# The causal masking of the first two attention chunks as an affine selection on GpSimd

### What does this kernel compute?

```python
# x: (8, 2048, 1024); 8 heads of 64, blocks of 256 keys, top-3 past blocks
z = x @ w_in                     # q, k, v | pool | gates
q, k = apply_rope(...), apply_rope(...)
...
s_own = jnp.einsum('bhqd,bhkd->bhqk', qf, k_own)
causal = (own * MOBA_BLOCK + key_off)[None, :] <= qpos[:, None]
s_own = jnp.where(causal, s_own, NEG)
p = jax.nn.softmax(jnp.concatenate([s_sel, s_own], axis=-1), axis=-1)
...                              # y_attn; pooling branch; gated merge; LayerNorm
...                              # conv FFN (d_ff 2816); LayerNorm
```

### What was edited?

For the chunks 0 and 1 the step `tri` belongs to GpSimd, which writes 0 where the key (partition) is past the query (column) by an affine selection in place; a semaphore of its own, `cut_early`, tells TensorE. For the chunks 2 and 3 it stays on VectorE. The place of the step in the list does not change.

```diff
+    early = [i for kind, *a in steps if kind == "tri" for i in a if ITEMS[i][0] < 2]
+    late = [i for kind, *a in steps if kind == "tri" for i in a if ITEMS[i][0] >= 2]
...
                 if p == b:
-                    at.wait_ge(tri_done, nTRI[("tri", i)])
+                    if c < 2:
+                        at.wait_ge(cut_early, early.index(i) + 1)
+                    else:
+                        at.wait_ge(tri_done, late.index(i) + 1)
...
-            elif kind == "tri":
+            elif kind == "tri" and ITEMS[a[0]][0] >= 2:
                 i, = a
                 pt = PT[i % 6]
                 dg = bcast(pt[:, 0:128], [[256, 2], [1, 128]])
...
+            elif kind == "tri" and ITEMS[a[0]][0] < 2:
+                i, = a
+                dg = bcast(PT[i % 6][:, 0:128], [[256, 2], [1, 128]])
+                at.wait_ge(exp_done, i + 1)
+                e.affine_select(out=dg, in_=dg, pattern=[[0, 2], [1, 128]], base=0, channel_multiplier=-1,
+                                compare_op=ALU.is_ge, fill=0.0).then_inc(cut_early, 1)
```

More of the change, by code:

```diff
@@ L585, in build_program @@
     dn_added, dn_stat, dn_var, dn_inv, dn_scaled, fin_step = sem("dn_added"), sem("dn_stat"), sem("dn_var"), sem("dn_inv"), sem("dn_scaled"), sem("fin_step")
-    mhalf_set, roped, fir_step, mixed, pow_done, biased = sem("mhalf_set"), sem("roped"), sem("fir_step"), sem("mixed"), sem("pow_done"), sem("biased")
+    mhalf_set, roped, fir_step, mixed, pow_done, biased, cut_early = sem("mhalf_set"), sem("roped"), sem("fir_step"), sem("mixed"), sem("pow_done"), sem("biased"), sem("cut_early")
     plan = order_of_tiles()
@@ L592, in build_program @@
     nU, nV, nPM, nACC, nPV = plan.count("u"), plan.count("v"), plan.count("pm"), plan.count("acc"), plan.count("pv")
-    nKM, nTRI, nSUB = plan.count("kmean"), plan.count("tri"), plan.count("psub")
+    nKM, nSUB = plan.count("kmean"), plan.count("psub")
+    early = [i for kind, *a in steps if kind == "tri" for i in a if ITEMS[i][0] < 2]
+    late = [i for kind, *a in steps if kind == "tri" for i in a if ITEMS[i][0] >= 2]
     nSIG, nM, nMIX = plan.count("sig"), plan.count("m"), plan.count("mix")
```

### What does the profiler show before the change?

How to read it: one execution, slowest core, us unless ns; L and a number is a source line. 1 busy time by engine, 2 the same in 40 slices (tenths; PEclk the granted TensorE clock), 3 DMA queues, 4 the chain that set the end, 5 groups by cost and what they waited for, 6 DMA issues and landing times.

```text
span 967.2 us, 16301 instructions; the slowest of 8 cores (959.7 to 967.2 us)
## 1 busy us (share of the span) xinstructions
PE 928.9 (96%) x5014; PEld 474.3 (49%) x5014; DVE 585.3 (61%) x1055; ACT 458.8 (47%) x839; POOL 227.3 (23%) x233
## 2 busy tenths in 40 slices
PE   3998999999999998999999999999999999999997
PEld 1454554666666653444444444444444444444443
DVE  6849755564433332666468787863767666664756
ACT  2265677677777741345544555650004555553000
POOL 5634546211111121445213231310000000000000
PEclk9999999999999999999999999999999999999998
DMA  9962200531112259474456655598325544440221
GB/s 143 180 130 57 55 1 25 89 67 37 34 34 52 48 130 165 126 182 118 131 112 152 138 111 109 108 221 140 131 88 153 87 77 77 78 75 2 98 98 66
DMA packets 30964, 94.91 MB, mean 98 GB/s; under 512 B 4880, under 2 KB 8336, under 8 KB 30240
## 3 DMA queue, kind: packets, MB, share of 16 engines
q0 software_dynamic: 12688, 52.70, 32.2%
q1 hardware_dynamic: 18192, 41.17, 13.3%
HBM read 125.11 MB, written 16.78 MB: 147 GB/s over the span
## 4 chain that ended last, share of the span: by engine, by line
PE 81%; DVE 6%; DMA 5%; issue 4%; POOL 1%; ACT 1%; SPq 0%; DVEq 0%; ACTq 0%; POOLq 0%
PE ps L857 27%; PE ps L877 16%; PE ps L816 9%; PE ps L837 5%; PE ps L708 4%; DMA wout<-wout 3%; PE ps L775 3%; PE ps L827 2%; PE ps L822 2%; PE ps L803 2%; PE ps L780 2%; PE ps L804 2%; PE ps L719 2%; PE ps L730 2%; DMA wqk<-wqk 2%
## 5 line engine op out<-in xcount | busy, mean ns | idle before, releaser
L857 PE MATMUL ps<-x1T,wgu 128*128 128x512 bf16 x1408 | 310.8, 379 | 3.7 <-DVE hT L1209 3.7
L857 PEld LDWEIGHTS ps<-x1T,wgu 128*128 128x128 bf16 x1408 | 137.1, 98 | 170.7 <-issue 7.6
L954 ACT ACTIVATE PT<-ps 128x512 bf16<-128x512 f32 (+1 forms) x288 | 154.1, 572 | 84.1 <-PE ps L780 59.1
L816 PE MATMUL ps<-xT,wm 128*128 128x512 bf16 x512 | 126.7, 380 | 0.0
L1199 DVE SCALAR_TENSOR_TENSOR cbuf<-abuf,small,cbuf 128x512 f32<-128x512 f32 x88 | 66.0, 750 | 89.4 <-ACT cbuf L999 89.2
L996 ACT ACTIVATE abuf<-ps 128x512 f32<-128x512 f32 x88 | 52.4, 595 | 110.7 <-PE ps L857 107.5
L1373 POOL DMA_DIRECT2D wgu<-wgu x44 | 24.0, 546 | 292.6 <-PE ps L857 292.2
L1202 DVE SCALAR_TENSOR_TENSOR cbuf<-abuf,small,cbuf 128x512 f32<-128x512 f32 x88 | 79.4, 902 | 9.2
L1349 POOL TENSOR_TENSOR mix<-m,m 128x512 bf16<-128x512 f32 x32 | 41.6, 1300 | 180.7 <-DVE m L1151 180.7
L775 PE MATMUL ps<-q,k 72*128 72x256 bf16 x288 | 79.0, 275 | 2.2 <-DMA q<-bT 2.1
L877 PE MATMUL ps<-wda,hT 128*128 128x512 bf16 (+1 forms) x363 | 80.6, 373 | 0.0
(11 more groups left out here) (148 smaller groups left out, 1228.1 us busy)
## 6 DMA issues: line engine op xcount, KB each, us to landing
wgu<-wgu POOLq DMA_DIRECT2D x44, 512.0 KB, 5.3
wm<-wm POOLq DMA_DIRECT2D x16, 768.0 KB, 8.2
xres<-x SPq DMA_DIRECT2D x16, 512.0 KB, 5.2
x1s<-row SPq DMA_DIRECT2D x16, 512.0 KB, 3.0
row<-x1s SPq DMA_DIRECT2D x16, 512.0 KB, 4.8
out<-row SPq DMA_DIRECT2D x32, 256.0 KB, 2.0
wda<-wd POOLq DMA_DIRECT2D x5, 512.0 KB, 7.0
wdb<-wd POOLq DMA_DIRECT2D x3, 768.0 KB, 20.4
```

The costliest lines, as they stand in the source:

```text
L816: m = e.matmul(out[:, :], wm[w][:, 8 * q + dt, :], xc[c][:, dt, :], start=dt == 0, stop=dt == 7)
L857: m = e.matmul(out[:, :], wgu[n % 3][:, k, dt, :], x1T[half][:, dt, c * 512:(c + 1) * 512], start=dt == 0, stop=dt == 7)
L954: e.activation(out=PT[i % 6][:, 0:n], in_=ps[i % 2][:, 0:n], func=AF.Exp, scale=0.125).then_inc(exp_done, 1)
```

### How fast was the old version?

| | |
|---|---|
| time, median of 3 (range) | 964.87 us (964.7 to 965.79) |
| profiled execution, its own time | 968.75 us |
| its span on the slowest core | 967.2 us |
| TensorE matmul busy | 928.9 us (96%) |
| VectorE busy | 585.3 us (61%) |
| ScalarE busy | 458.8 us (47%) |
| GpSimd busy | 227.3 us (23%) |

### What was predicted before the run?

TensorE was taken as the nominal bound, though not full at 60 to 100 us. A gain of 3.5 us less 1.3 us of new waits gave about -2.3 us, so 962.6 us, range 958.5 to 968.5.

### Faster or slower?

Change in run time: +0.34%.

| | kernel before | with the change |
|---|---|---|
| time, median of 3 and of 5 (range) | 964.87 us (964.7 to 965.79) | 968.85 us (968.23 to 969.07) |
| ratio to the kernel before | 1 | 1.0034 (95% interval 1.0023 to 1.0046) |
| span of the profiled execution's slowest core | 967.2 us (core 0) | 967.3 us (core 3) |
| VectorE / GpSimd busy, same cores | 585.3 / 227.3 us | 572.7 / 239.6 us |

The kernel is slower by 0.34%, some 3.3 us (2.2 to 4.4 by the interval; the two medians of the table lie 4.0 us apart). Some executions of these kernels are longer (1043.77 us once for the kernel before, with a granted clock of 0.90 to 0.93 on the four cores of one die); the ratios leave such executions out, the medians of the experiments do not.

The account below looks back on a forecast made before the run.

Parts of the forecast that it names:

- I put 1 to 1.5 us of new TensorE waits: First two chunks: selections queue in order behind up to four window-sum additions on GpSimd; 1 to 1.5 us set against the gain.
- In an engine about half idle: GpSimd, to take 32 selections, 18 us in all, was said to be about half idle but to work in order.
- The gain, 3.5 of the 4.6 us that TensorE was idle at 60 to 100 us: With 32 maskings off VectorE, 3.5 us of TensorE's 4.6 us idle time at 60 to 100 us come back.
- The freed time: VectorE loses 32 of 64 maskings in the first two chunks, freeing at least 32 x 0.29 = 9.4 us.
- The selection's cost, "0.55 us": One GpSimd selection touching 256 columns, estimated from its 512-column subtraction of 1106 ns: 0.55 us, 18 us in all.
- The strongest other way, 969.5 us: Selections of 1 us or more behind window sums and rotary additions; half stall TensorE 0.5 us each, 8 us; slower: 0.30.
- The gain should reach the end: Nothing after 165 us has fixed timing, so the predicted gain of about 2.3 us should last to the kernel's end.

### Why was the prediction wrong?

The prediction was 962.6 us, faster by 2.3 (its own sum, -3.5 + 1.3, gives 2.2); the kernel took 968.85 us (ratio 1.0034).

**Main cause.** A selection stood on GpSimd behind up to four window-sum additions (4.9 us, from 74.23 to 79.11 us at the worst place) or a pair of rotary additions (2.5 us), and TensorE reached the product that needs it first. TensorE's waits for the masking of the first two chunks went from 6.0 us, for the minimum, to 10.3 us, for the selection, on a core with full clock; the merge behind it started 3.6 us later. With nothing altered but GpSimd's order, each selection two items earlier, the ratio to the kernel before fell from 1.0034 to 0.9947, and no engine waited for a selection. With just six of the 32 maskings given back to VectorE it fell to 0.9962.

**The step that failed: "I put 1 to 1.5 us of new TensorE waits".** It was 10.3 us, in eight waits, of which six make 9.6. The mechanism had been named (in order, up to four additions, a product two items later) but not priced. The trace of the kernel before allowed an estimate: four additions of 1115 ns are 4.5 us, and the whole 80 items of these chunks take about 110 us, 1.4 us each, so two items give 2.8 us. By this estimate a selection right behind the largest sum is late by 1.7 us even if the sum starts as soon as its place in the list allows; three of the four such sums were followed by a wait, of 2.86, 1.60 and 1.45 us. A wait behind other work in the same list is priced from the longest work that stands ahead, against the lead of the consumer, and not from how busy the engine is.

**"In an engine about half idle".** True (8.6 to 10.4 of 20 us busy in the windows read), and no help: GpSimd's idle time is time in which it waits for ScalarE or VectorE in order, and when a window sum starts, it runs in one piece.

**The gain, 3.5 of the 4.6 us that TensorE was idle at 60 to 100 us.** Right in kind, too small. Without any masking in the first two chunks the ratio to the kernel before was 0.9937, 6.1 us less. The freed time had been put at 32 x 0.29 us = 9.4 us, by the median; over 50 to 180 us the mean of a minimum was 499 ns, so it was some 16 us (32 x 0.5). Nor was there only little to be won behind 100 us: a wait of 1.4 us for the minimum at 118 us went too.

**The selection's cost, "0.55 us".** Near, and somewhat high: 406 ns in the median, 452 in the mean.

**The strongest other way, 969.5 us** (its sum, 8 less 3.5, gives 969.4). It put the waits in the right place, behind window sums and rotary additions, but that its time was almost the outcome is in part luck: selections of 1 us or more and 16 waits of half a microsecond were expected; there were eight waits of 1.3 us in the mean, for selections of 0.4 us. The 8 us of new waits and the 3.5 us of gain were both too small (10.3 and up to 6.1), and the two errors nearly cancel. A slower kernel was given a chance of 0.30.

**"The gain should reach the end".** It held, for a loss: 3.6 us at the start of the merge, 3.7 us at its end and in the whole span, on the same core.

The load of the added selections had little part in the 10.3 us. Before each of the six runs of additions that the longest waits stood behind, GpSimd had been idle for 1.3 to 6.3 us, waiting for ScalarE or VectorE, so the selections had not held their start back; and the largest sum took 4.9 us in the changed kernel as in the one with the earlier selections. With 32 selections added beside the minimum, on a tile that nobody reads, the kernel took 1.0025 times as long, 2.4 us, but there VectorE's 32 minima took longer, 18.4 us together instead of 16.4, and the changed kernel has no minima in these chunks. What stays open is how much of the later waits follows from the earlier ones: the largest sum started at 74.23 us, in the kernel before at 72.45 us, and TensorE had waited 1.70 us just before; that one led to the other was not tried.

### What carries over to other kernels?

Before a short instruction moves to another engine, write down what stands just ahead of it in that engine's list, add up the longest such run, and compare it with the time that the consumer gives; the engine's busy share says nothing of it. A move of work between in-order engines needs a new place in the list as well: here the same 32 selections cost 3.3 us where the minimum had stood and saved 5.1 us two items earlier. Here an engine that waits early for its input was cheaper than one that is reached too late: GpSimd's 9.9 us of idle time in front of the earlier selections made no one wait.

### What did the runs show of the hardware?

The minimum (bf16, two inputs in SBUF) is slowed by GpSimd. In the trace of the kernel before, core 5, the 36 minima that ran while GpSimd was idle took 274 to 294 ns, and the 28 that met a GpSimd instruction took 519 ns in the median and up to 1356. In the trace it goes by which began first. The 16 slow ones (453 to 1356 ns) all began while a GpSimd `TENSOR_TENSOR` was running, and all ended 144 to 152 ns after it; the 8 that began before the GpSimd instruction did took 273 to 284 ns. (Three of the others met only the issue of a DMA, and one, of 275 ns, began during an addition and was not slowed.) VectorE's timeline and then GpSimd's, on core 5 of the kernel before:

```profile
158.31 1.36 DVE L1115 TENSOR_TENSOR PT<-PT,tri 128x256 bf16<-128x256 bf16 x1
```

```profile
158.25 1.27 POOL L1311 TENSOR_TENSOR kst<-t,t 128x512 bf16<-128x512 f32 x1
159.48 1.11 POOL L1329 TENSOR_TENSOR P<-U 128x527 f32<-128x527 f32 x1
```

The rotary addition ends at 159.52 us, the minimum at 159.67 us. The Trainium skill, "GPSIMD Engine Reference", section "Key points", says that GpSimd shares its SBUF interfaces with VectorE, and that VectorE's instructions with two SBUF inputs contend for them; this case's trace agrees. It seems to go the other way too: the changed kernel's longest selection on core 5, 1289 ns against 406 in the median, ran beside a pooling subtraction and a short multiplication of VectorE that each read two SBUF tiles, and ended with the second of them.

That the selection isn't let past the sum ahead of it is what 79.06 us shows above. The Trainium skill, "PSUM — Partial Sum Buffer", section "Engine vs sequencer instructions", says that the queues of ScalarE, VectorE and GpSimd are strictly first in, first out; the trace agrees.

Behind the longest wait TensorE's granted clock was lower on some cores. On core 3 of the changed kernel the 2.8 us without a matmul were followed by 5.8 us at a granted clock of 0.50, the lower of the two levels (1.2 GHz), windows on that core:

```profile
75.70:78.50 2.80, 0.00 (x0) 0.00 (x1) 1.15 (x3) 0.71 (x2) 2.66 (x4) 0.84 0.00 0
78.50:84.30 5.80, 5.77 (x23) 3.04 (x24) 4.10 (x8) 1.09 (x2) 1.93 (x5) 0.50 0.83 148
```

Core 5 had the same gap and stayed at 1.00:

```profile
79.60:85.30 5.70, 5.69 (x41) 3.52 (x42) 5.28 (x10) 2.60 (x5) 1.91 (x5) 1.00 0.62 106
```

Five of the eight cores show a lower clock between 60 and 100 us, none of the kernel before; that one has it on two cores at 160 to 180 us. The main cause does not need it, since core 5 lost 3.6 us at a granted clock of 1.00. What decides on which core the clock falls wasn't tried.
